# A two-block fp32 decoder on one core: the order of work at the start and at the end of the kernel is rearranged

## The edit

- At the start x is loaded in five pieces instead of four (the first 512 columns as two pieces of 256), and each weight tile is issued one piece later; the bytes come in the same order. TensorE transposes the first two pairs of x ahead of the transpose of the relative bias, ScalarE and VectorE make both pairs before they split the first weight tile, and the copy of the bias comes later on VectorE.
- The transpose of the recurrence's parameters moves from key 3 to key 8 (its copy from 4 to 9).
- The first two attention groups start at keys 13 and 23 instead of 12 and 22. In every group VectorE takes the last of the three scalings that GpSimd did.
- The last quad goes through its last four tiles for the first 128 tokens, and then for the second 128. The final norm and scaling are laid out by token half: VectorE finishes the first half alone with a fused multiply, and the second is shared by ScalarE, VectorE and GpSimd. The output is stored in four pieces of 512 KB instead of eight of 256 KB.

```diff
@@ -49,7 +49,7 @@
 
 
 
-SWA_FIRST = (12, 22, 33, 45)
+SWA_FIRST = (13, 23, 33, 45)
 SWA_BIAS, SWA_MAX, SWA_EXP, SWA_NORM, SWA_TR, SWA_TRCOPY, SWA_AV, SWA_OUT = 1, 1, (3, 4, 6), 6, 8, 8, 9, 9
 
 
...
@@ -560,6 +560,24 @@
                 pe_sub_wide(pe, Q, s, op, ready, base, nth, after_wide)
                 if hook:
                     hook("pe", pe, s)
+
+        def quad_pe_last(pe, Q, op, ready, base):
+
+            for s in range(4):
+                pe_sub_wide(pe, Q, s, op, ready, base, 3, True)
+            for tb in range(TB):
+                acc = psum[:, 2 + tb]
+                for s in range(4, 8):
+                    slot = s % SPLIT_SLOTS
+                    pe.wait_ge(lo_done, 8 * Q + s + 1)
+                    hi, lo = rows_512(w_hi[:, slot]), rows_512(w_lo[:, slot])
+                    for kt in range(2):
+                        k = 2 * s + kt
+                        xh, xl = op[:, k, tb * P:(tb + 1) * P], op[:, k, S + tb * P:S + (tb + 1) * P]
+                        nc.tensor.matmul(acc, xh, hi[:, kt], start=False, stop=False)
+                        nc.tensor.matmul(acc, xh, lo[:, kt], start=False, stop=False)
+                        ins = nc.tensor.matmul(acc, xl, hi[:, kt], start=False, stop=(k == KT - 1))
+                ins.then_inc(pe_count, 4 - 2 * tb)
 
         def quad_split(which, eng, Q, leave, hook=None):
 
@@ -637,12 +655,14 @@
             eng.wait_ge(seq_sem[which], seq[which])
 
 
+        X_COLS = ((0, 256), (256, 512), (512, 1024), (1024, 1536), (1536, D))
+
         def start_sync(sp):
             sp.dma_start(prow[0:32, 0], norm_mix.rearrange("l (t p) -> (l t) p", p=P)).then_inc(norm_in, 16)
-            for c in range(4):
-                cols = slice(4 * c * P, 4 * (c + 1) * P)
-                sp.dma_start(h[:, :, cols], x[0, :, cols].rearrange("(b p) d -> p b d", p=P)).then_inc(x_in[c], 16)
-                load_quad(sp, 0, w_even_in, 0, EVEN_IN_COLS[0], False, (c,))
+            for c, (a, b) in enumerate(X_COLS):
+                sp.dma_start(h[:, :, a:b], x[0, :, a:b].rearrange("(b p) d -> p b d", p=P)).then_inc(x_in[c], 16)
+                if c:
+                    load_quad(sp, 0, w_even_in, 0, EVEN_IN_COLS[0], False, (c - 1,))
             sp.dma_start(prow[C_W:C_W + 4 * NL, 1], even_conv_w[0].rearrange("w (t p) -> (w t) p", p=P)).then_inc(lru_in, 16)
             for at_row, v in ((C_B, even_conv_b), (C_BA, even_gate_a_b), (C_BX, even_gate_x_b), (C_LAM, even_lru_lambda)):
                 sp.dma_start(prow[at_row:at_row + NL, 1], v[0].rearrange("(t p) -> t p", p=P)).then_inc(lru_in, 16)
...
@@ -707,15 +727,15 @@
             pool.dma_start(bias[:, g % 2], src).then_inc(bias_in[g % 2], 16)
             pool.wait_ge(bias_in[g % 2], 16 * (g // 2 + 1))
             if g >= 2:
-                pool.wait_ge(swa_p, 3 * (g - 1))
+                pool.wait_ge(swa_p, 2 * (g - 1))
 
             pool.memset(bias[0:64, g % 2, :, 0:64], NEG).then_inc(bias_ready, 1)
             pool.memset(bias[64:128, g % 2, :, 192:256], NEG).then_inc(bias_ready, 1)
 
         def x_pe_pair(pe, m):
 
-            if m % 2 == 0:
-                pe.wait_ge(x_in[m // 2], 16)
+            if m < 2 or m % 2 == 0:
+                pe.wait_ge(x_in[m if m < 2 else 1 + m // 2], 16)
             if m >= 4:
                 pe.wait_ge(hg_ready, 2 * (m - 4) + 2)
             turn_pair(pe, 4 + m % 4, 2 * m)
@@ -724,10 +744,12 @@
             pe.wait_ge(const_done, CONSTS)
             pe.wait_ge(norm_in, 16 * 3)
             nc.tensor.transpose(psum[:, 0, 0:80], prow[0:80, 0], ident[0:80, 0:80]).then_inc(par_pe, 1)
+            x_pe_pair(pe, 0)
+            x_pe_pair(pe, 1)
             pe.wait_ge(rel_in, 16)
-            nc.tensor.transpose(psum[:, 1, 0:NB], rel_rows[0:NB], ident[0:NB, 0:NB]).then_inc(par_pe, 1)
-            for m in range(4):
-                x_pe_pair(pe, m)
+            nc.tensor.transpose(psum[:, 3, 0:NB], rel_rows[0:NB], ident[0:NB, 0:NB]).then_inc(par_pe, 1)
+            x_pe_pair(pe, 2)
+            x_pe_pair(pe, 3)
             pe.wait_ge(par_done, 1)
 
         def x_act_hi(act, m):
@@ -737,7 +759,9 @@
             turn_act(act, 0, 4 + m % 4, 2 * m)
 
         def x_act_square(act, m):
-            act.wait_ge(x_in[m // 2], 16)
+            act.wait_ge(x_in[1 + m // 2], 16)
+            if m < 2:
+                act.wait_ge(x_in[0], 16)
             square_act(act, 0, m // 2, m % 2)
 
         def x_act_pair(act, m):
@@ -751,8 +775,8 @@
             act.preload_act_table(ACT.Square)
 
             x_act_hi(act, 0)
+            x_act_hi(act, 1)
             split_hi(act, 0, 0 - AHEAD)
-            x_act_hi(act, 1)
             split_hi(act, 0, 1 - AHEAD)
             x_act_square(act, 0)
             x_act_square(act, 1)
@@ -764,12 +788,12 @@
             dve.memset(rel_rows[0:NB], 0.0).then_inc(rel_zero, 1)
             dve.wait_ge(par_pe, 1)
             dve.tensor_copy(pcol[:, 0, 0:80], psum[:, 0, 0:80]).then_inc(par_done, 1)
-            dve.wait_ge(par_pe, 2)
-            dve.tensor_copy(relT[0:HA], psum[0:HA, 1, 0:NB]).then_inc(rel_t, 1)
             dve.wait_ge(par_done, 1)
             x_dve_lo(dve, 0)
+            x_dve_lo(dve, 1)
             split_lo(dve, 0, 0 - AHEAD)
-            x_dve_lo(dve, 1)
+            dve.wait_ge(par_pe, 2)
+            dve.tensor_copy(relT[0:HA], psum[0:HA, 3, 0:NB]).then_inc(rel_t, 1)
             split_lo(dve, 0, 1 - AHEAD)
             x_dve_lo(dve, 2)
             x_dve_lo(dve, 3)
@@ -907,18 +931,25 @@
             dve.wait_ge(swa_exp, 9 * (g + 1))
             link("dve", dve, dve.tensor_tensor(smx[:, 6], smx[:, 4], smx[:, 5], ALU.add))
             dve.reciprocal(smx[:, 7], smx[:, 6]).then_inc(swa_r, 1)
+            dve.wait_ge(swa_r, g + 1)
+            swa_scale(dve, 2, swa_p_last)
+
+        def swa_scale(eng, n, signal):
+            c0, c1 = ((0, 4), (4, 6), (6, 8))[n]
+            p = part(lg[:, n], n)
+            r = smx[:, 7, c0:c1].unsqueeze(2).to_broadcast([P, c1 - c0, SHAPES[n][1]])
+            eng.tensor_tensor(p, p, r, ALU.mult).then_inc(signal, 1)
 
         def swa_norm_pool(pool, g):
             pool.wait_ge(bias_ready, 2 * min(g + 2, 4))
             pool.wait_ge(swa_r, g + 1)
-            for n, (c0, c1) in enumerate(((0, 4), (4, 6), (6, 8))):
-                p = part(lg[:, n], n)
-                r = smx[:, 7, c0:c1].unsqueeze(2).to_broadcast([P, c1 - c0, SHAPES[n][1]])
-                pool.tensor_tensor(p, p, r, ALU.mult).then_inc(swa_p, 1)
+            swa_scale(pool, 0, swa_p)
+            swa_scale(pool, 1, swa_p)
 
         def swa_tr_pe(pe, g):
             key = SWA_FIRST[g] + SWA_TR
-            pe.wait_ge(swa_p, 3 * (g + 1))
+            pe.wait_ge(swa_p, 2 * (g + 1))
+            pe.wait_ge(swa_p_last, g + 1)
             if g:
                 pe.wait_ge(ff_ready, even_out_count(("swa", g - 1)))
             if before(LRU_GATES, key):
@@ -1067,8 +1098,8 @@
         for m in range(4, 8):
             at_key("act", m - 4, x_act_pair, m)
             at_key("dve", m - 4, x_dve_lo, m)
-        at_key("pe", 3, lru_par_pe)
-        at_key("dve", 4, lru_par_dve)
+        at_key("pe", 8, lru_par_pe)
+        at_key("dve", 9, lru_par_dve)
         at_key("act", 9, kpad_act)
         at_key("act", LRU_LAMBDA, lambda_act)
         at_key("dve", LRU_LAMBDA + 2, lambda_dve)
@@ -1249,7 +1280,10 @@
             if which == "sp":
                 load_quad(eng, Q, w, row, col, True)
             elif which == "pe":
-                quad_pe_wide(eng, Q, op, ready, base, nth, after_wide, hook)
+                if isinstance(Q, int) and Q == Q_END - 1:
+                    quad_pe_last(eng, Q, op, ready, base)
+                else:
+                    quad_pe_wide(eng, Q, op, ready, base, nth, after_wide, hook)
             else:
                 quad_split_wide(which, eng, Q, leave, hook, until)
 
...
@@ -1292,7 +1326,7 @@
             def down(c, n, prep=None, hook=None, until=8):
                 Q = Q0 + 8 * c + 4 + n
                 run_quad_wide(which, eng, Q, wd, D * c, 512 * n, ff_op, ff_ready, A0 + KT * c,
-                              lambda which, eng: residual(which, eng, Q, n, prep), n, hook, n > 0, until)
+                              (lambda which, eng: residual(which, eng, Q, n, prep)) if until == 8 else end_leave, n, hook, n > 0, until)
 
             up(0, 0, both(norm_hook(nrm), turn_hook(nrm, 3, Q0 - 1)), True)
             with eng.Fori(1, 4) as g:
...
@@ -1342,53 +1375,56 @@
             pool.wait_ge(g_in, 16)
             for n in range(3):
                 pool.wait_ge(bank_free, 4 * (Q_LAST + n) + 4)
-                for tb in range(TB):
-                    cols = slice(4 * P * n, 4 * P * (n + 1))
-                    pool.tensor_tensor(y_tok[:, tb, cols], h[:, tb, cols], g_fin[:, cols], ALU.mult).then_inc(fin_mul, 1)
-
-        def end_scale(which, eng, tb):
-
-            eng.wait_ge(rstd_done, LAST_NORM + tb + 1)
-            eng.wait_ge(fin_mul, 6)
```

(84 more changed lines are left out.)

## The program it belongs to

```python
def reference(x, rel_bias, norm_mix, even_w_in, ...):
    h = x
    for layer in range(DEPTH):
        j = layer // 2
        hn = rms_norm(h, norm_mix[layer])
        if layer % 2 == 0:
            mix = even_mixer(hn, even_w_in[j], ...)
        else:
            mix = odd_mixer(hn, odd_w_in[j], odd_w_out[j])
        h = h + mix
        h = h + squared_relu_mlp(rms_norm(h, norm_mlp[layer]), w_up[layer], w_down[layer])
    return rms_norm(h, final_norm)
```

## Where the time went without the edit

| | |
|---|---|
| median of 3 runs | 2127.47 us |
| the profiled execution's own time | 2127.58 us |
| its span in the profile | 2125.8 us |
| TensorE (PE) busy | 2100.9 us, 99% |
| VectorE (DVE) busy | 1233.2 us, 58% |
| ScalarE (ACT) busy | 1079.1 us, 51% |
| GpSimd (POOL) busy | 50.4 us, 2% |
| HBM read / written | 387.53 MB / 2.12 MB |
| granted TensorE clock, mean | 0.997 of full speed |

### Profiler output for the unedited kernel

How to read it: one execution, slowest core, us unless ns; L and a number is a source line. 1 busy time by engine, 2 the same in 40 slices (tenths; PEclk the granted TensorE clock), 3 DMA queues, 4 the chain that set the end, 5 groups by cost and what they waited for, 6 DMA issues and landing times.

```text
span 2125.8 us, 30062 instructions
## 1 busy us (share of the span) xinstructions
PE 2100.9 (99%) x10823; PEld 1787.8 (84%) x10823; DVE 1233.2 (58%) x1565; ACT 1079.1 (51%) x1578; POOL 50.4 (2%) x87
## 2 busy tenths in 40 slices
PE   8999999999999999999999999999999999999997
PEld 7888888888888888888888888888888888888886
DVE  5687656546555655655545544566556545655654
ACT  6578555435534544554444555455435434534554
POOL 3121000000000000000000000000000000000000
PEclk9999999999999999999999999999999999999999
DMA  8454655665666566655666544655566666666664
GB/s 249 144 164 139 195 181 188 191 195 179 198 196 189 181 199 193 188 188 188 188 190 189 181 134 129 198 179 189 194 191 188 191 195 188 184 200 180 197 193 133
DMA packets 297983, 390.97 MB, mean 184 GB/s; under 512 B 12288, under 2 KB 204960, under 8 KB 297760
## 3 DMA queue, kind: packets, MB, share of 16 engines
q1 hardware_dynamic: 296816, 385.98, 58.2%
q0 software_dynamic: 944, 3.70, 0.6%
q10 hardware_dynamic: 128, 0.03, 0.0%
HBM read 387.53 MB, written 2.12 MB: 183 GB/s over the span
## 4 chain that ended last, share of the span: by engine, by line
PE 98%; ACT 1%; DVE 0%; POOL 0%; issue 0%; DMA 0%; ACTq 0%; POOLq 0%; DVEq 0%
PE psum L394 48%; PE psum L419 15%; PE psum L420 15%; PE psum L421 15%; PE psum L453 1%; PE psum L1147 0%; POOL relu_sq L917 0%; PE psum L1173 0%; PE psum L859 0%; PE psum L1189 0%; PE psum L997 0%; DMA mix<-in_rel_bias_dram 0%; PE psum L856 0%; PE psum L1175 0%; PE psum L1191 0%
## 5 line engine op out<-in xcount | busy, mean ns | idle before, releaser
L373 DVE TENSOR_TENSOR w_split<-raw,w_split 128x1024 fp32r<-128x1024 f32 x728 | 887.5, 1229 | 751.2 <-ACT w_split L366 750.9
L366 ACT ACTIVATE w_split<-raw 128x1024 fp32r<-128x1024 f32 x728 | 764.5, 1058 | 818.4 <-PE psum L421 488.9
L394 PE MATMUL psum<-hg_op,w_split 128*128 128x512 f32 (+1 forms) x6016 | 1063.1, 338 | 1.3 <-DVE hg_op L470 1.3
L394 PEld LDWEIGHTS psum<-hg_op,w_split 128*128 128x128 f32 x6016 | 917.4, 189 | 136.4 <-issue 3.3
L419 PE MATMUL psum<-w_split,ff_op 128*128 128x512 f32 x1280 | 499.3, 390 | 0.0
L421 PE MATMUL psum<-w_split,ff_op 128*128 128x512 f32 x1280 | 498.1, 389 | 0.0
L420 PE MATMUL psum<-w_split,ff_op 128*128 128x512 f32 x1280 | 498.0, 389 | 0.0
L421 PEld LDWEIGHTS psum<-w_split,ff_op 128*128 128x128 f32 x1280 | 240.3, 188 | 50.3
L419 PEld LDWEIGHTS psum<-w_split,ff_op 128*128 128x128 f32 x1280 | 240.3, 188 | 49.4
L420 PEld LDWEIGHTS psum<-w_split,ff_op 128*128 128x128 f32 x1280 | 240.3, 188 | 48.9
L434 ACT ACTIVATE cross<-psum 128x256 f32<-128x256 f32 x188 | 66.0, 377 | 61.8 <-PE psum L394 61.6
(11 more groups left out here) (151 smaller groups left out, 624.7 us busy)
## 6 DMA issues: line engine op xcount, KB each, us to landing
raw<-in_w_up_dram SPq DMA_DIRECT2D x256, 512.0 KB, 3.8
raw<-in_w_down_dram SPq DMA_DIRECT2D x256, 512.0 KB, 3.8
raw<-in_odd_w_in_dram SPq DMA_DIRECT2D x96, 512.0 KB, 4.1
raw<-in_even_w_in_dram SPq DMA_DIRECT2D x56, 512.0 KB, 4.0
raw<-in_even_w_out_dram SPq DMA_DIRECT2D x32, 512.0 KB, 3.8
raw<-in_odd_w_out_dram SPq DMA_DIRECT2D x32, 512.0 KB, 3.8
h<-in_x_dram SPq DMA_DIRECT2D x4, 512.0 KB, 7.5
mix<-rel_dram POOLq DMA_DIRECT2D x4, 512.0 KB, 6.1
```

The costliest lines, as they stand in the source:

```text
L366: act.activation(w_hi[:, slot], raw[:, rs], ACT.Copy).then_inc(hi_done, 1)
L373: dve.tensor_tensor(w_lo[:, slot], raw[:, rs], w_hi[:, slot].bitcast(F32), ALU.subtract).then_inc(lo_done, 1)
L394: ins = nc.tensor.matmul(o, l, r, start=(k == 0 and n == 0), stop=(k == KT - 1 and n == 1), skip_group_check=True)
```

## Expected

TensorE, busy 99% of the span, bounds the kernel, so only gaps near the start and the tail can give time. 7.4 + 3.2 = 10.6 us off 2127.5 gives 2116.9 us, in 8 of 10 cases 2112.5 to 2121.0.

## On the chip

The edit hardly moved the run time (-0.4%).

The changed kernel takes 2118.74 us, the median of 6 runs (2118.17 to 2119.17), against 2127.51 us for the kernel before in the same comparison (2126.46 to 2128.27). The ratio is 0.996, with a 95% interval of 0.995 to 0.997: 8.8 us faster, with the interval from about 6 to 11 us.

The account below looks back on a forecast made before the run.

Parts of the forecast that it names:

- The end: Tail behind the last matmul: transfer bounds it; half of the output's 6.4 us, 3.2 us, leaves the path.
- The parameter transpose: Start: at key 8 TensorE's 2.2 us wait for x goes, and 1.7 us lost at a lowered clock returns.
- The head: Start: the 2.1 us wait for the relative bias leaves, but ScalarE meets the second weight tile; 0.8 us counted.
- The attention groups: Mixer: first group's wait of 1.0 us and two GpSimd waits, 2.0, go; 0.3 off for delayed weight splits.
- The rival: Earlier TensorE outruns the splits, gaps only move; 15.4 us lost against 10.6 won, 2132.3 us; slower given 0.02.

## Looking back

### Why the prediction was right in the sum, with one step wrong and one too small

The forecast was 2116.9 us, 10.6 us off the kernel before; measured were 2118.74 us, 8.8 off. The main cause of the gain is the end: with the end's edits alone, the kernel took 2122.94 us against 2127.26, 4.3 of the 8.8 us. The attention groups' edits alone gave 2.5 us, moving the parameter transpose five tiles later, alone, 1.6, and putting the head (the loads and transposes of x at the start) back as before in the changed kernel cost 0.3, which can't be told from nothing. 4.3 + 2.5 + 1.6 + 0.3 = 8.7 us, so by their medians the parts add up to the whole; the 95% interval of each reaches about 2 us to either side. That the sum came so near is in part luck: the term of the parameter transpose was 2.3 us too large and that of the end 1.1 too small.

**The end, forecast 3.2 us, measured 4.3: the mechanism was right and the size too small.** The prediction said that the transfer of 2.1 MB bounds the tail and that half of its 6.4 us leaves the path. The DMA view bears that out: one block from 2118.4 to 2124.9 us before, two of 2.7 us after, with 2.5 us of rest between them. Three things were not in the term. The four stores move at about 390 GB/s (1.05 MB in 2.7 us) where the eight moved at about 330, so that the part left on the path is 2.7 and not 3.2. The second half's chain from residual add to the end of the reciprocal shrank from 3.25 to 2.25 us. And 0.77 us went back, since the first store behind that chain now waits for 1024 columns to be scaled instead of 512 (1.21 us against 0.44). That the half-by-half order of the matmuls is needed was shown by taking it out: VectorE's 4.7 us on the first half then make its add of the second 3.3 us late, and the kernel takes 2121.68 us.

**The parameter transpose, forecast 2.2 + 1.7 us, measured 1.6: this is the step that failed.** The prediction read TensorE's wait of 2.2 us ahead of this transpose and the slow tile behind it (4.58 us, at a granted clock of 0.61 and 0.50) as two prices of one gap. Both belong to the clock history of one execution, in which the first weight tile was fast (3.02 us). The same start was traced twice more, with only the end's and only the attention groups' edits made: the first tile took 5.08 and 4.47 us, the gap 1.36 and 1.35, and the tile behind it 3.06 both times. With the end's edits the second tile began 1.83 us later than in the profile of before; the shorter gap took up 0.8 of that and the faster tile behind it 1.5, and the sixth tile began at 32.50 us instead of 33.04. So the slow tile is no price that the gap always has. With the transpose alone moved five tiles later, the first tile took 5.21 us, the gap was gone, and the sixth tile began at 30.87 us: 1.6 us ahead of 32.50, which is the short gap (1.36) and the transpose itself (0.24). What the move gives in an execution with a fast first tile was not seen.

**The head, forecast 0.8 us, measured 0.3 and not to be told from nothing.** The wait of 2.1 us for the relative bias left the path, as the prediction said, and one of 1.3 for the first tile's operand with it; but 3.3 us of waits for pieces of x came in their place, 2.5 of them for the third piece. The first tile did start earlier, at 11.34 and 11.30 us in two traces with the new head against 11.95 to 12.37 in five with the old one. Behind that tile nothing of it can be told from the spread between executions: the tile took 5.07 and 4.71 us with the new head and 3.02 to 5.21 with the old one, and the second tile began at 17.05 and 16.63 us against 15.83 to 17.81. That the time won is spent at the lower clock fits these numbers and isn't shown by them. With TensorE kept busy by eleven spare transposes through the wait for x, the first tile took 3.74 us, the second began at 16.23, and the last matmul came 0.85 us earlier than in the changed kernel's trace; the median of 2117.99 us can't be told from 2118.74.

The Trainium skill bears on this: "TensorE: Matmul & The Clock Gate", Part 1, says that the throttled level is the default and that activity releases it, and that the number of slow matmuls at a kernel's start differs from run to run. The traces agree on the second point: with one and the same start the first tile took 3.02, 4.47, 5.08 and 5.21 us in four executions. On the first, the one trace with the spare transposes (3.74 us) fits.

**The attention groups, forecast 1.0 + 2.0 - 0.3 us, measured 2.5.** The first group's wait of 1.0 us went, as the step said. The two of 1.0 for GpSimd became one of 0.5. Not foreseen was a wait of 0.8 us of the third group for ScalarE's sigmoids, which free its banks. The second group, one tile later, now ends right ahead of the recurrence's first gates, so that ScalarE still has that group's output to write (1.21 us) and a weight tile to split (1.06) when the gates are ready; the table load of 1.28 us and the sigmoids come behind, and end 5.4 us after the gates began, against 4.2 before. In the trace with these edits alone the stretch from the sixth tile to the last matmul is 2.1 us shorter.

**The rival**, that ScalarE and VectorE would hold more ahead of the splits and the gaps only move, did not come about: TensorE's idle time fell from 24.9 to 16.3 us, and of the new waits in the mixer the longest is 0.8 us.

### What to carry to other kernels

A wait for another engine can hide part of what the waiting engine lost before it (here 0.8 of 1.8 us), so the price of a gap is not its length in one trace but how much sooner the work behind it starts once the gap is gone; compare the time of a fixed point behind it in two traces. Before a slow stretch is booked to the gap ahead of it, look for a second execution with the same instructions: here two runs made for other parts of the change held one for nothing. At the end of a kernel, finish the last accumulation one output half at a time, if the half's remaining work and its store fit into the matmul time of the other half; here 4.7 us of VectorE work fitted into 5.4 us of matmuls.

### What the runs showed of the hardware

The clock's rise at the start of the program is not the same from one execution to the next, and the granted clock in the windows doesn't show it. In the kernel after, the column says 1.00 for 11.3 to 15.3 us (first row), while the transposes just before take 421 ns in the median and the same transposes 270 to 273 ns from 16.3 us on (the rows of their line in two windows; ns min/median/max):

```profile
11.30:15.30 4.00, 3.96 (x12) 1.00 1.08 360
```

```profile
L453 PE MATMUL psum<-ident,h x8: 421/421/478, 9.7 to 11.3; 128*128 128x128 f32 x8
```

```profile
L453 PE MATMUL psum<-ident,h x7: 270/272/273, 16.3 to 16.9; 128*128 128x128 f32 x7
```

Eight of them took 1.97 us and then 1.03. By these durations TensorE was at the lower of its two levels (1.2 GHz) there, and the 16 matmuls of the first tile took 5.07 us against 3.03 for the second. The Trainium skill's "TensorE: Matmul & The Clock Gate", Part 1, "Seeing it yourself", warns that a profile's clock events should not be fully trusted; the trace agrees, and in these first 16 us the durations are the better witness.

The other surprise is the stores' rate: 2.1 MB in eight stores of 256 KB took some 6.4 us of the DMA engines, and each megabyte in two stores of 512 KB 2.7 us. The packets fell from 1152 to 576 for the same bytes. That the larger packets are the reason is argued from these two counts and was not tried by itself.
